# Two attention stages of an encoder layer: finishing of outputs moved from DVE to Pool and ACT

**Profile.** How to read it: one execution, slowest core, us unless ns; L and a number is a source line. 1 busy time by engine, 2 the same in 40 slices (tenths; PEclk the granted TensorE clock), 3 DMA queues, 4 the chain that set the end, 5 groups by cost and what they waited for, 6 DMA issues and landing times. The chain is left out here.

```text
span 2142.7 us, 31589 instructions
## 1 busy us (share of the span) xinstructions
PE 1958.9 (91%) x10106; PEld 1638.1 (76%) x10106; DVE 1355.6 (63%) x2052; ACT 1080.1 (50%) x1533; POOL 193.2 (9%) x176
## 2 busy tenths in 40 slices
PE   7999999999998898799988899998069999999997
PEld 7877777888886777688878778886058888888885
DVE  4346543120002898799976554343989999999994
ACT  4355544221112776566656711110158888888884
POOL 3300002000000000000005000000021111111110
PEclk9999999999998999999999899998579999999998
DMA  4146578343521542011126433331379999999993
GB/s 158 37 109 179 140 191 245 115 132 116 226 73 45 166 119 73 27 40 36 33 81 222 153 117 120 118 129 65 159 267 391 396 389 401 391 402 395 401 392 92
DMA packets 210005, 393.18 MB, mean 184 GB/s; under 512 B 32616, under 2 KB 111720, under 8 KB 209264
## 3 DMA queue, kind: packets, MB, share of 16 engines
q1 hardware_dynamic: 205184, 374.98, 49.7%
q0 software_dynamic: 4752, 17.30, 3.2%
HBM read 317.21 MB, written 75.01 MB: 183 GB/s over the span
## 5 line engine op out<-in xcount | busy, mean ns | idle before, releaser
L2458 DVE TENSOR_TENSOR e_lo<-raw,e_hi 128x1024 fp32r<-128x1024 f32 x384 | 463.3, 1266 | 35.2 <-ACT e_hi L2412 33.4
L2412 ACT ACTIVATE e_hi<-raw 128x1024 fp32r<-128x1024 f32 x384 | 389.3, 1066 | 46.7 <-PE Gps L2350 17.8
L786 DVE TENSOR_TENSOR WL<-w_raw,WH 128x1024 fp32r<-128x1024 f32 (+1 forms) x52 | 61.8, 1192 | 250.1 <-ACT WH L576 250.1
L1026 PE MATMUL PB<-WL,hT_hi 128*128 128x512 f32 x448 | 174.3, 389 | 0.0
L1027 PE MATMUL PB<-WH,hT_lo 128*128 128x512 f32 x448 | 174.3, 389 | 0.0
L1025 PE MATMUL PB<-WH,hT_hi 128*128 128x512 f32 x448 | 174.3, 389 | 0.0
L671 ACT ACTIVATE p_out<-PB 128x512 f32<-128x512 f32 x64 | 38.3, 598 | 248.3 <-PE PB L1027 229.2
L957 PE MATMUL PB<-hT_hi,WH 128*128 128x512 f32 (+1 forms) x368 | 121.8, 391 | 7.3 <-ACT nstat L665 5.3
L1402 PE MATMUL PS<-kb,q 96*128 96x512 f32 x384 | 105.5, 411 | 9.7 <-ACT e L1534 8.5
L959 PE MATMUL PB<-hT_lo,WH 128*128 128x512 f32 (+1 forms) x368 | 112.7, 366 | 0.0
L961 PE MATMUL PB<-hT_hi,WL 128*128 128x512 f32 (+1 forms) x368 | 112.2, 365 | 0.0
(11 more groups left out here) (328 smaller groups left out, 4414.4 us busy)
## 6 DMA issues: line engine op xcount, KB each, us to landing
raw<-in_w_exp_gate SPq DMA_DIRECT2D x128, 512.0 KB, 5.4
raw<-in_w_exp_up SPq DMA_DIRECT2D x128, 512.0 KB, 6.6
raw<-in_w_exp_down SPq DMA_DIRECT2D x128, 512.0 KB, 5.9
w_raw<-in_w_in SPq DMA_DIRECT2D x47, 512.0 KB, 5.0
s_sig<-p_out SPq DMA_DIRECT2D x48, 256.0 KB, 2.0
msig<-s_sig SPq DMA_DIRECT2D x48, 256.0 KB, 2.8
q<-s_qa SPq DMA_DIRECT2D x32, 256.0 KB, 4.7
q<-s_qc SPq DMA_DIRECT2D x32, 256.0 KB, 3.8
```

What stands on the lines that cost most here:

```text
L1026: nc.tensor.matmul(bank, top, WL[:, w, cols], start=False, stop=False)
L2412: nc.scalar.activation(e_hi[s % SPLIT][:], raw[(KT + SLOTS * j + s) % RAW][:], ACT.Copy).then_inc(S["w_hi"], 1)
L2458: nc.vector.tensor_tensor(e_lo[s % SPLIT][:], raw[at][:], e_hi[s % SPLIT][:].bitcast(F32), ALU.subtract)\
```

**Old kernel.**

| what | value |
|---|---|
| time, median of 3 runs | 2141.3 us (2139.53 to 2142.57) |
| the profiled execution, its own time / span | 2144.44 us / 2142.7 us |
| busy, whole span: PE / DVE / ACT / POOL | 1958.9 / 1355.6 / 1080.1 / 193.2 us |
| stage A, about 700 to 862 us: busy in the 50 us from 750, PE / DVE / ACT / POOL | 45.68 / 45.20 / 37.58 / 2.01 us |
| stage B, about 870 to 1110 us: busy in the 50 us from 1000, PE / DVE / ACT / POOL | 50.00 / 46.64 / 30.64 / 0.00 us |
| stage A, from one tile to the same head of the next (first L1506 of a unit at 775.66 and 797.02 us) | 21.36 us |
| the four units between: first L1506 to first L1506 | 4.51, 5.68, 6.48, 4.69 us |
| means in stage A, 690 to 850 us: L1646 / L1638 / L1619 (DVE) | 346 / 1284 / 1219 ns |
| the same: L1506 / L1497 dist / L1514 / L1524 (ACT) | 1142 / 1137 / 1025 / 298 ns |
| means in stage B: L1710 / L1681 / L1703 / L1705 / L1695 / L1691 (DVE) | 1222 / 1214 / 281 / 291 / 284 / 163 ns |
| the same: L1534 / its accumulator read / L1544 (ACT) | 1199 / 200 / 1024 ns |
| Pool, power of a 128x1 / 128x4 operand (L1932, L467 / L1345) | 544, 667 / 1008 ns |

**Task.**

```python
def diff_attention(...):                      # stage A: 4 heads, v 128 wide
    def block(qb, pb):
        sc = einsum('bqmhd,bkmhd->bmhqk', qb, ka) * scale - slopes * dist   # two maps m
        p = softmax(sc, axis=-1)
        attn = p[:, 0] - lam * p[:, 1]
        return einsum('bhqk,bkhe->bqhe', attn, va)
    oa = sweep_query_blocks(block, qa, positions)          # 8 blocks of 128 rows
    oa = rms_norm(oa, out_g) * (1.0 - lam_init)            # per head, over its 128 columns

def latent_attention(...):                    # stage B: 8 heads, v 64 wide
    def block(qb):
        sc = einsum('bqhd,bkhd->bhqk', qb, k) * scale
        p = softmax(sc, axis=-1)
        return einsum('bhqk,bkhe->bqhe', p, v)
```

**Modification.** Stage A: DVE keeps only the subtraction and the join. ACT scales the product into `o4` (new step `o_a`, between the copy of the transposition and the exponentials). Pool takes, head by head, variance, power, scaling and gain. Stage B: ACT copies the first half of the product (`left_b`, ahead of the high copy) and scales the outputs (`o_b`, between the high copy and the exponential); DVE keeps the reciprocal and the sum. The wait of PE for a free output moves from the fold to the product.

```diff
@@ Pool, stage A
-                    pool.wait_ge(A["var"], done(t + 1))
-                    nc.gpsimd.tensor_tensor(rs, var, neg_half[:], ALU.pow).then_inc(A["rs"], 1)
+                    for h in range(A_HEADS):
+                        n, v = U_A * t + h, slice(h * P, (h + 1) * P)
+                        pool.wait_ge(A["sq"], done(n + 1))
+                        pool.wait_ge(A["scaled"], done(n))
+                        pool.sem_inc(L["gate"], 1)
+                        nc.gpsimd.tensor_scalar(var[:, h:h + 1], ssq[:, h:h + 1], 1.0 / A_VDIM, EPS, ALU.mult, ALU.add).then_inc(A["var"], 1)
+                        pool.wait_ge(A["var"], done(n + 1))
+                        nc.gpsimd.tensor_tensor(rs[:, h:h + 1], var[:, h:h + 1], neg_half[:, 0:1], ALU.pow).then_inc(A["rs"], 1)
+                        pool.wait_ge(A["rs"], done(n + 1))
+                        if h == 0:
+                            pool.wait_ge(A["sent"], landed(t))
+                        pool.sem_inc(L["gate"], 1)
+                        nc.gpsimd.tensor_scalar(out[:, v], o4[:, v], rs[:, h:h + 1], None, ALU.mult).then_inc(A["scaled"], 1)
+                        pool.wait_ge(A["scaled"], done(n + 1))
+                        nc.gpsimd.tensor_tensor(out[:, v], out[:, v], go[:], ALU.mult).then_inc(A["out"], 1)
@@ PE, stage B: pv_b and back_b
                     pe.wait_ge(B["sum"], done(n - 1))
-
+                    pe.wait_ge(B["o"], done(n - 1))
...
                     pe.wait_ge(B["sum"], done(n + 1))
-                    pe.wait_ge(B["o"], done(n - 1))
@@ ACT, stage A
+                def o_a(t, h):
+
+                    n = U_A * t + h
                     act.wait_ge(A["pv"], done(n + 1))
+                    act.wait_ge(A["scaled"], done(n - 3))
+                    nc.scalar.activation(o4[:, h * P:(h + 1) * P], PO[h % 2][:, 0:P], ACT.Copy, scale=rc[:, 2 * h:2 * h + 1])\
+                      .then_inc(A["o"], 1)
...
-                sweep(act, [(2, pt(A, U_A)), (0, exp_a), (0, dist_a), (3, sq_a)], U_A, T, peel_last=True)
+                sweep(act, [(2, pt(A, U_A)), (3, o_a), (0, exp_a), (0, dist_a), (3, sq_a)], U_A, T, peel_last=True)
@@ ACT, stage B
-                sweep(act, [(2, hi_b), (0, exp_b)], U_B, T)
+
+                def left_b(t, h):
+
+                    n = U_B * t + h
+                    act.wait_ge(B["pv"], done(n + 1))
+                    act.wait_ge(B["back"], done(n - 1))
+                    nc.scalar.activation(o_sum[h % 2], PO[h % 2][:, 0:P], ACT.Copy).then_inc(B["left"], 1)
+
+                def o_b(t, h):
+                    n = U_B * t + h
+                    act.wait_ge(B["back"], done(n + 1))
+                    act.wait_ge(B["den"], done(n + 1))
+                    if h % 4 == 0:
+                        act.wait_ge(B[f"sent{h // 4}"], landed(t))
+                    nc.scalar.activation(out[:, h * B_VDIM:(h + 1) * B_VDIM], PO[h % 2][:, 2 * P:2 * P + B_VDIM], ACT.Copy,
+                                         scale=rc[:, h:h + 1]).then_inc(B["o"], 1)
+                act.wait_ge(A["sent"], landed(T))
+                sweep(act, [(4, left_b), (2, hi_b), (5, o_b), (0, exp_b)], U_B, T)
@@ DVE, stage A: o_a, norm_a and out_a go
-                    nc.vector.tensor_scalar(o4[:, h * P:(h + 1) * P], PO[h % 2][:, 0:P], rc[:, k:k + 1], None, ALU.mult)\
...
-                    dve.wait_ge(A["sq"], done(U_A * t + U_A))
-                    dve.wait_ge(A["out"], done(4 * t))
-                    nc.vector.tensor_scalar(var, ssq, 1.0 / A_VDIM, EPS, ALU.mult, ALU.add).then_inc(A["var"], 1)
...
-                        nc.vector.scalar_tensor_tensor(out=out[:, v], in0=o4[:, v], scalar=rs[:, i:i + 1], in1=go[:],
-                                                       op0=ALU.mult, op1=ALU.mult).then_inc(A["out"], 1)
...
-                sweep(dve, [(0, sub_a), (1, comb), (4, out_a), (3, o_a), (3, norm_a)], U_A, T)
+                sweep(dve, [(0, sub_a), (1, comb)], U_A, T)
@@ DVE, stage B: o_b and the copy go
+                def sum_b(t, h):
+
                     n = U_B * t + h
...
+                    dve.wait_ge(B["exp"], done(n + 1))
+                    dve.wait_ge(B["o"], done(n - 7) if not isinstance(t, int) or t else 1)
+                    nc.vector.reciprocal(rc[:, h:h + 1], sm[:, h:h + 1]).then_inc(B["den"], 1)
+                    dve.wait_ge(B["left"], done(n + 1))
                     nc.vector.tensor_tensor(o_sum[h % 2], PO[h % 2][:, P:2 * P], o_sum[h % 2], ALU.add).then_inc(B["sum"], 1)
...
-                sweep(dve, [(0, max_b), (5, o_b), (4, sum_b), (2, lo_b)], U_B, T)
+                sweep(dve, [(0, max_b), (4, sum_b), (2, lo_b)], U_B, T)
```

More of the change, by code:

```diff
@@ L1163, in sems @@
             return {n: flags.enter_context(nc.semaphore(prefix + n)) for n in names.split()}
-        L = sems("a_", "k_a0 k_a1 k_a2 k_a3 v_a k_b v_b k_c v_c pads half small_in consts pos lam ready gate dve act")
-        A = sems("aa_", "q_in0 q_in1 q_in2 q_in3 s dist sub0 bias exp0 exp1 comb tr pt pv sq o var rs out sent")
-        B = sems("ab_", "q_in0 q_in1 q_in2 q_in3 v_hi v_lo s bias exp tr pt lo pv sum back o sent0 sent1")
+        L = sems("a_", "k_a0 k_a1 k_a2 k_a3 v_a k_b v_b k_c v_c small_in consts pos lam ready gate dve act")
+        A = sems("aa_", "q_in0 q_in1 q_in2 q_in3 s dist sub0 bias exp0 exp1 comb tr pt pv sq o var rs scaled out sent")
+        B = sems("ab_", "q_in0 q_in1 q_in2 q_in3 v_hi v_lo s bias exp tr pt lo pv left sum den back o sent0 sent1")
         C = sems("ac_", "q_in0 q_in1 q_in2 q_in3 s sub bias exp den tr pt pv o sent0 sent1 esk")
@@ L1315, in _ @@
             def _(pool):
-                pool.sem_inc(A["rs"], CREDIT)
+                for n in ("var", "rs", "scaled", "out"):
+                    pool.sem_inc(A[n], CREDIT)
                 nc.gpsimd.memset(neg_half[:], -0.5).then_inc(L["consts"], 1)
@@ L1342, in _ @@
                     pool.sem_clear(old)
+                pool.wait_ge(L["ready"], 1)
                 with pool.Fori(0, T) as t:
-                    pool.wait_ge(A["var"], done(t + 1))
-                    nc.gpsimd.tensor_tensor(rs, var, neg_half[:], ALU.pow).then_inc(A["rs"], 1)
+                    for h in range(A_HEADS):
[13 more added lines that the diff above has]
+                        nc.gpsimd.tensor_tensor(out[:, v], out[:, v], go[:], ALU.mult).then_inc(A["out"], 1)
                 merge_in.split(pool)
@@ L1481, in _ @@
             def _(act):
-                for X, names in ((A, ("dist", "exp0", "exp1", "pt", "sq")), (B, ("exp", "pt")), (C, ("exp", "pt", "esk"))):
+                for X, names in ((A, ("dist", "exp0", "exp1", "pt", "sq", "o")), (B, ("exp", "pt", "left", "o")), (C, ("exp", "pt", "esk"))):
                     for n in names:
@@ L1515, in pt @@
                     return fn
+                def o_a(t, h):
+                    n = U_A * t + h
+                    act.wait_ge(A["pv"], done(n + 1))
+                    act.wait_ge(A["scaled"], done(n - 3))
+                    nc.scalar.activation(o4[:, h * P:(h + 1) * P], PO[h % 2][:, 0:P], ACT.Copy, scale=rc[:, 2 * h:2 * h + 1])\
+                      .then_inc(A["o"], 1)
                 def sq_a(t, h):
                     n = U_A * t + h
-                    act.wait_ge(A["pv"], done(n + 1))
                     act.wait_ge(A["o"], done(n + 1))
-                    act.wait_ge(A["var"], done(t))
+                    act.wait_ge(A["var"], done(n - 3))
                     act.wait_ge(A["sq"], done(n))
@@ L1575, in _ @@
                 ch = Chain(dve, L["dve"])
-                for X, names in ((A, ("sub0", "bias", "comb", "o", "var", "out")), (B, ("bias", "lo", "sum", "o")), (C, ("sub", "bias", "den", "o"))):
+                for X, names in ((A, ("sub0", "bias", "comb")), (B, ("bias", "lo", "sum", "den")), (C, ("sub", "bias", "den", "o"))):
                     for n in names:
```

**Estimate beforehand.** Stage A was taken as paced by DVE, then by a chain over the engines and ACT's distances; stage B by the transposed tile's ring. Gains of 11 + 5 = 16 us gave 2126 us, range 2116 to 2138.

**Effect.** New time over old: 0.9970, so close to no change.

The changed kernel takes 2137.22 us (median of 11 runs, 2135.03 to 2142.99); the kernel before, run beside it, 2142.57 us. The ratio is 0.997, 95% interval 0.996 to 0.998. So by the medians it is 5.4 us faster where 16 us were forecast. A second comparison, on another occasion, gave 2136.8 us against 2143.24 us, ratio 0.9963 (0.995 to 0.9975). The ratios aren't the quotients of the two medians (0.9975 and 0.9970); taken by them the gain is 6.4 and 7.9 us, with intervals of 4.3 to 8.6 and 5.4 to 10.7 us.

A forecast was written before the change was run, and what follows sets the result against it.

The forecast's parts named there:

- 11 from stage A: Stage A: a tile falls from 21.36 to 19.9 us, 1.5 us less, over 8 tiles about 11 us.
- 5 from stage B: Stage B: 0.08 us saved a unit for 64 units, 5 us.
- this wait: Stage A, tile's end: the first subtraction of a tile must still wait for the last exponentials and the distances, 1.14 us.
- The two units that it took for stretched: Stage A, tile's end: units of 5.68 and 6.48 us before, entered in the new tile's sum as 6.2 + 4.9 us.
- the plain units: Stage A: the two unstretched units of a tile, about 4.5 us each before, forecast at 4.45 + 4.35 us.
- a chain of waits over the engines: Stage A: score, subtraction, product, transposition, copy, new scaling on ACT, exponential; about 4.4 us a unit.
- the ring through the one transposed tile: Stage B: transposition, high copy, low part, next transposition; 3.61 us a turn, 3.53 in the first turns, binding as hard as DVE.
- 0.08 us a unit: Stage B: gain from the earlier sum letting the fold and the product go sooner, taken for 64 units.
- the prediction's 0.9 us: Stage B: DVE work taken out, 0.9 us, expected to become mostly a wait.
- The way to the other side: Stages A and B: ACT delays exponentials or high copy by 0.2 us a unit, costing about 19 us; slower overall given 0.08.
- The forecast's 2146 us: Whole kernel: end time if ACT's delays cost about 19 us in 96 units, with the tile-end gain kept.

**Why the prediction was too high by a factor of three.**

The prediction said 16 us: 11 from stage A, 5 from stage B, faster with a chance of 0.8. Measured were 7.6 and 2.9 us in the two stages, and 5.4 us in the medians (6.4 by the ratio). The direction was right, and the time of 2137.2 us lies within the range of 2116 to 2138 us but at its end; the size was wrong.

**The main cause: in stage A the time taken from DVE was on the path in one unit of four, and at the tile's end ACT took DVE's place.** The change takes 3.5 us of DVE work and waiting out of each tile, and the tile got 1.09 us shorter, 21.36 to 20.27 us. All of that is the unit of 5.68 us, in which DVE had waited for the squares and which now takes 4.53. The long unit over the tile's end stayed at 6.47 us (6.48 before): DVE now waits 14.7 us in seven tile ends for ACT's distances, where it waited 5.1 us before; with the distances on one column instead of 1024 this unit fell to 5.61, and stage A was 7.4 us shorter, 5.8 of it by that work. The prediction had named this wait. The two units that it took for stretched, 6.2 + 4.9 = 11.1 us, were measured as 6.47 + 4.53 = 11.00.

**The step that failed in stage A is the plain units.** The two were forecast at 4.45 + 4.35 = 8.80 us, by a chain of waits over the engines that I put at 4.4 us, and came out at 4.75 + 4.52 = 9.27, no shorter than the 4.69 and 4.51 of before. Half of this is PE's own queue: 1.74 us from the first load of the score product to that of the value product, 1.90 to the transposition, 0.87 to the next score product, 4.51 in all. With DVE's joins at 1.28 us instead of up to 1.57 the plain units stayed; with the new scaling on ACT also moved out of the way of the exponentials they closed at 4.50 to 4.52, with no wait left in PE's queue. So 0.22 us a tile, somewhat under 2 us in all, couldn't be had. The other half, 0.24 us a tile or 2 us in all, is the new scaling on ACT: in the first unit of a tile, 4.74 us, it held up the exponentials, and behind them it cost nothing (4.50).

**A clock step that the prediction didn't have.** In each of the five profiles in which ACT scales ahead of the exponentials and the distances are whole, the unit behind one of the tile's ends took 6.33 us instead of 4.74, and the granted clock there is lower. Windows of the kernel after (stretch, length, busy us and instructions of PE, PEld, DVE, ACT and Pool, granted clock, DMA share, GB/s), at an earlier tile's end and at this one:

```profile
763.00:770.00 7.00, 5.33 (x38) 4.44 (x36) 5.54 (x11) 4.99 (x11) 2.01 (x5) 1.00 0.88 244
...
785.00:791.00 6.00, 5.29 (x22) 4.44 (x23) 5.52 (x11) 3.23 (x8) 2.34 (x5) 0.72 0.77 214
```

0.72 of full speed over these 6 us is a mixture of the two levels, 2.4 and 1.2 GHz; ahead of it PE had waited 1.93 and 0.38 us for DVE's subtractions. It costs 1.6 us. In the kernel before PE waits 1.58 us there, and no unit of its two profiles shows it; nor does any with the scaling on ACT later, where PE waits 1.69 us, or with the distances on one column, where it waits 1.09. But the waits of 1.93 and 0.38 us stand at each of the seven tile ends and the step at only one, so that the longer wait brings it fits the profiles and isn't shown.

**Stage B: DVE was not the limit, as forecast, but the size was too big.** The prediction said that the ring through the one transposed tile binds, so that the DVE time taken out becomes a wait, and that 0.08 us a unit is left, 5 us. The ring did close in 3.53 us with DVE idle for 0.57 us of it. That is the 0.28 us of the scaling and the 0.28 of the copy that left DVE; the prediction's 0.9 us was too much. But the mean went down by 0.046 us a unit, 2.9 us in all: 3.61 us was one of several kinds of turn (25 of 63 already took 3.53), the mean was 3.587, and 14 turns of 3.61 remained. Nor is the ring alone: PE's weight loads of a turn, 0.83 + 1.27 + 0.38 + 1.05 = 3.53 us, now follow one another without a wait, so PE's own queue may be the limit as well, and no run separates the two.

**What the sum left out: everything behind stage B.** The prediction put it at nothing. At the end of B the changed kernel is 10.2 us ahead in both pairs of profiles. The profiled executions as wholes are 8.2 and 11.7 us apart, yet the medians of all executions only 5.4 and 6.4. So no profile shows where the medians lose what the two stages gained, and that part stays open. Two things are seen. One is a new wait: at the start of stage C, DVE waits 4.0 us for the last store of stage B to land, and C begins 3.9 us after the last fold instead of 2.8 (4.5 instead of 2.9 in the second pair). With an output tile of its own for C it began after 2.0 us, and the whole was 1.7 us faster than the full change beside it, though within the intervals of both. With Pool narrowed or the scaling on ACT later the store landed early, and C began after 2.5 us without that tile: the wait isn't in every profile. The other is the spread of stage C, whose code is the same: from 93.8 to 103.7 us in eleven profiles, with a granted clock from 0.98 down to 0.89 of full speed. These two runs, its shortest, with the scaling on ACT later and Pool narrowed, and its longest, with the change in stage A alone, show it over the whole of C:

```profile
1097.90:1191.70 93.80, 85.36 (x696) 83.68 (x696) 63.67 (x224) 70.03 (x208) 30.37 (x18) 0.98 0.66 211
```

```profile
1109.00:1212.70 103.70, 93.17 (x700) 92.07 (x699) 66.69 (x223) 70.36 (x208) 30.29 (x18) 0.89 0.58 191
```

Pool's and ACT's busy times are the same in both; PE's clock isn't. Taken as time lost to the clock, 0.02 of 93.8 us and 0.11 of 103.7 us, an estimate, it makes 9.5 of the 9.9 us between them. But from the kernel before to the one after, C grew by 2.8 us in one pair of profiles and shrank by 1.2 in the other, so one or two profiles of each kernel can't tell whether the change makes slow stretches more likely. The change in stage B alone, 2.9 us shorter in its stage and yet at a ratio of 1.001, and the change in stage A alone speak for some of that: the latter's 11 executions have a mean granted clock of 0.957 against 0.960 in the 25 of the kernel before beside it, over 2140 us an estimate of 6 us. In the second comparison of the full change it is 0.9589 against 0.9593, 1 us.

**The way to the other side** was that ACT, with two more pieces, would delay its other work by 0.2 us in each unit of both stages. It did not: in the second to seventh tile, and apart from the unit with the clock step, no unit of stage A is more than 0.07 us longer than before (the first of a tile, 4.69 to 4.76), and no turn of B is longer than before. The delay was there in one unit of four, 0.24 us of scaling, and took the place of work that had left DVE. (The forecast's 2146 us for this case doesn't add up either: 2141.3 us with 19 lost and the 11 of stage A kept is 2149.)

**What to carry to other kernels.**

Work taken off an engine that looks full is worth nothing where another engine's queue is back to back. Read the weight loads of PE over one unit, start to start, before adding up chains of waits: if the steps follow each other at the same distances where there is a short wait and where there is none, as here at 1.75 and 1.74 us, PE is the floor, and a wait of 0.2 us in brackets is hidden behind matmuls under way. Compare units by their place in the tile, not by their length, or a gain is put down to the wrong one. Then look at what stands behind the stage: its last store may land later than before, and a stage with a clock that comes and goes can hide or feign 5 us in a single profile.

**What the runs showed of the hardware.**

Pool's product of two tiles and DVE's join hold each other up. In the full change Pool starts at the same moment, keeps its 0.46 us, and DVE's join takes 1.56 us instead of 1.28; kernel after:

```profile
776.26 1.56 DVE L1676 SCALAR_TENSOR_TENSOR e<-e,small,e 128x1024 f32<-128x1024 f32 x1
776.27 0.47 POOL L1360 TENSOR_TENSOR out<-out,go 128x128 f32<-128x128 f32 x1
```

With the scaling on ACT later, DVE starts 0.28 us ahead, its join takes its 1.28 us, and Pool's 0.46 us become 1.32:

```profile
774.83 1.28 DVE L1676 SCALAR_TENSOR_TENSOR e<-e,small,e 128x1024 f32<-128x1024 f32 x1
...
775.11 1.32 POOL L1360 TENSOR_TENSOR out<-out,go 128x128 f32<-128x128 f32 x1
```

Even on a single column Pool's product took 1.26 us when the join had begun 0.08 us ahead of it, against 0.19 us alone. So it isn't a sharing of speed: the one that comes first keeps its time, and the second gets longer by nearly all that is left of the first, 0.28 of 0.46 us, 0.86 of 1.00 and 1.07 of 1.20. DVE's subtraction, which reads one of its operands from PSUM, kept its mean of 1219 ns with Pool at work beside it. The Trainium skill's page "SBUF — State Buffer" has this in its section "Who interferes with whom": a DVE instruction with two SBUF inputs contends with a GpSimd instruction that reads SBUF, and the order of issue decides which of the two is held up. The trace agrees in both orders, 1.56 instead of 1.28 us for DVE and 1.32 instead of 0.46 for Pool.

On this kernel it cost nothing, because neither engine was the limit there: with Pool narrowed stage A took 176.4 us, against 175.9 us of the full change.
